# A hybrid trunk step on one core: the odd diagonal's products behind the last level, column-group stages side by side, and the last down block by thirds of the tokens

## The diff under test

Three things. First, the products of odd tokens are formed in a GpSimd stage of their own at the last level, after TensorE has used the level of pairs; TensorE waits for them there, and the counter `s_ke` counts eight instead of seven per head. Second, the table of slots is changed so that stages whose matmuls write groups of 32 output rows stand beside each other. Third, the last down block runs through the tokens by thirds (k = 8 * third + channel group), the squares, sums, gains, transposes and stores of the first two row tiles are put between the pieces of the later thirds, VectorE takes the second third's gains from ScalarE, and the pairs of end banks change from three in turn to the list `PAIR`.

```diff
           ("taps_k", 24), ("silu_k", 25), ("decay_load", 25), ("interq_load", 25), ("vs1", 26), ("vsum", 27)],
-    "A": [("decay", 1), ("ada_load0", 2), ("alpha_hi", 3), ("scores", 6), ("keys", 6), ("interq", 8), ("vs0", 8), ("alpha_lo", 9),
-          ("masked", 12), ("ada0", 13), ("chunk0", 13), ("chunk1", 13), ("chunk2", 13), ("ada_load1", 13), ("vs1", 14), ("vsum", 15),
+    "A": [("decay", 1), ("ada_load0", 2), ("alpha_hi", 3), ("scores", 8), ("keys", 8), ("vs0", 8), ("interq", 8), ("alpha_lo", 9),
+          ("masked", 12), ("chunk0", 13), ("chunk1", 13), ("chunk2", 13), ("ada_load1", 13), ("ada0", 14), ("vs1", 14), ("vsum", 15),
           ("chunk3", 15), ("chunk4", 19), ("chunk5", 19), ("ada1", 21), ("chunk6", 21), ("chunk7", 21), ("sample_out", 23),
           ("ada_load2", 24), ("samples0", 27), ("samples1", 29), ("ada2", 31), ("alpha", 31), ("ada_load3", 32), ("sums", 36),
           ("gate0", 36), ("level0_k", 38), ("ada3", 40), ("level0", 40), ("norm", 40), ("level1_k", 41), ("level1", 45), ("adas", 46),
           ("turn0", 46), ("level2_k", 46), ("level2", 47), ("gate1", 47), ("turn1", 47)],
     "B": [("ada_load0", 3), ("conv_q", 7), ("taps_q", 8), ("vs0", 8), ("silu_q", 10), ("ada0", 14), ("level3", 14), ("vs1", 14),
-          ("vsum", 15), ("ada_load1", 15), ("level4", 16), ("level5", 20), ("level6", 22), ("ada1", 22), ("conv_k", 24),
-          ("level7", 26), ("taps_k", 26), ("ada_load2", 27), ("masked", 30), ("keys", 30), ("silu_k", 31), ("chunk0", 31),
-          ("chunk1", 32), ("chunk2", 33), ("gate_r0", 33), ("decay_load", 33), ("chunk3", 34), ("chunk4", 35), ("gate0", 35),
-          ("ada2", 35), ("chunk5", 36), ("ada_load3", 36), ("chunk6", 37), ("chunk7", 38), ("sample_out", 39), ("interq_load", 39),
-          ("samples0", 40), ("samples1", 42), ("ada3", 42), ("norm", 43), ("gate_r1", 44), ("turn0", 46), ("adas", 47), ("gate1", 47),
-          ("turn1", 47)],
-    "L": [("ada_load0", 2), ("level3", 2), ("level4", 4), ("ada0", 5), ("level5_k", 6), ("level5", 6), ("gate_r0", 7),
-          ("ada_load1", 8), ("level6_k", 8), ("level6", 8), ("level7", 10), ("ada1", 11), ("keys", 12), ("masked", 13),
-          ("chunk0", 13), ("chunk1", 13), ("ada_load2", 14), ("chunk2", 14), ("gate0", 14), ("chunk3", 15), ("chunk4", 15),
+          ("ada_load1", 15), ("vsum", 16), ("level4", 16), ("level5", 20), ("level6", 22), ("ada1", 22), ("conv_k", 24),
+          ("level7", 26), ("taps_k", 26), ("ada_load2", 26), ("masked", 30), ("keys", 30), ("ada2", 30), ("silu_k", 31),
+          ("chunk0", 31), ("ada_load3", 31), ("chunk1", 32), ("chunk2", 33), ("gate_r0", 33), ("decay_load", 33), ("chunk3", 34),
+          ("chunk4", 35), ("gate0", 35), ("chunk5", 36), ("chunk6", 37), ("chunk7", 38), ("ada3", 39), ("sample_out", 39),
+          ("interq_load", 39), ("samples0", 40), ("samples1", 42), ("norm", 43), ("gate_r1", 44), ("turn0", 46), ("adas", 47),
+          ("gate1", 47), ("turn1", 47)],
+    "L": [("ada_load0", 2), ("level3", 2), ("level4", 4), ("level5_k", 6), ("ada0", 6), ("level5", 6), ("gate_r0", 7),
+          ("ada_load1", 7), ("level6_k", 8), ("level6", 8), ("level7", 10), ("keys", 12), ("ada1", 12), ("masked", 13),
+          ("chunk0", 13), ("chunk1", 13), ("ada_load2", 13), ("chunk2", 14), ("gate0", 14), ("chunk3", 15), ("chunk4", 15),
           ("chunk5", 16), ("chunk6", 16), ("chunk7", 17), ("ada2", 18), ("ada_load3", 18), ("sample_out", 18), ("gate_r1", 18),
           ("samples0", 19), ("norm", 19), ("ada3", 20), ("samples1", 21), ("adas", 22), ("turn0", 22), ("gate1", 23), ("turn1", 23)],
 }
...
                             pe.wait_ge(s_qe, i * (NL - 1) + (l + 1))
-                            pe.wait_ge(s_ke, i * (NL - 1) + (l + 1))
+                            pe.wait_ge(s_ke, i * NL + (l + 1))
 
                             if l == PAIRS:
                                 for b in range(2):
...
+                            pe.wait_ge(s_ke, i * NL + NL)
                             full(pe.matmul(use(n)[:, :], g.ones[:, :], halves(KD[:, 0:SEQ], PAIRS, 1), start=True, stop=True))
                             bank = use(n + 1)
...
@@ -1468,11 +1469,14 @@
                         else:
                             wl = level_window(w, l - 1)
                             wait_use(pool, wl, i, USE[wl][f"level{l - 1}"] + USES[f"level{l - 1}"] - 1)
-                        if l == PAIRS:
-                            pool.tensor_tensor(halves(KD[:, 0:T], l, 1), halves(Q[1][:, :], l, 1), halves(K[1][:, :], l, 1), ALU.mult)
                         pool.wait_ge(s_E, i * NL + (l + 1))
                         top = T if LEVELS[l] <= SLEN // 2 else SEQ
                         pool.tensor_tensor(halves(KD[:, 0:top], l, 0), halves(K[1][:, 0:top], l, 0), halves(TB[:, 0:top], l, 0),
+                                           ALU.mult).then_inc(s_ke, 1)
+                    elif name == f"level{NL - 1}":
+
+                        wait_use(pool, w, i, USE[w][f"level{PAIRS}"] + USES[f"level{PAIRS}"] - 1)
+                        pool.tensor_tensor(halves(KD[:, 0:T], PAIRS, 1), halves(Q[1][:, :], PAIRS, 1), halves(K[1][:, :], PAIRS, 1),
                                            ALU.mult).then_inc(s_ke, 1)
                     elif name == "masked":
                         wait_read(pool, w, i, "keys")
...
                 banks = [ring[(eighth + k) % 8] for k in range(PIECES[step[0]])]
                 eighth += PIECES[step[0]]
+            elif step == ("down", NBLK - 1):
+                banks = [4, 5, 0, 1, 2, 3, 6, 7] + [0, 1, 2, 3] * 4
             elif step[0] == "down":
...
+            elif kind == "down" and pl.last:
+                e.wait_ge(s_piece, pl.full(k) + 1)
             elif kind == "down":
                 nh, r = k // 12, k % 12
...
+        PAIR = (0, 0, 0, 1, 2, 0, 1, 2, 0)
+        PAIR_BEFORE = {t: max([x for x in range(t) if PAIR[x] == PAIR[t]], default=None) for t in range(NT)}
         DONE_WITH = ((0, 1), (2, 3, 4), (5, 6, 7, 8))
         third = lambda t: min((t * P + P - 1) // PC, NPC - 1)
         PARTS = [(0, 512), (512, 512), (SEQ, NS)]
...
@@ -2258,8 +2268,44 @@
                         tile3(pl, t)
                 elif kind == "seven":
                     seven(b, pl)
+                elif kind == "down" and pl.last:
+                    last_down(b, pl)
                 elif kind == "down":
                     down(b, pl)
+
+            def last_down(b, pl):
+
+                def half_piece(k, f):
+
+                    c, n = divmod(k, KC)
+                    bnk, turns = pl.piece(k)
+                    if f == 0:
+                        wait(pe, s_pf[bnk], turns)
+                    s, _, before = pl.half(2 * (n // 4) + f)
+                    pe.wait_ge(s_lo, before + 1)
+                    c0, w = span(c)
+                    for m, (x, y) in enumerate(((Wh, Ah), (Wh, Al), (Wl, Ah))):
+                        last = pe.matmul(g.ps[bnk][:, 0:w], x(s)[:, n % 4, :], y[:, f, c0:c0 + w],
+                                         start=(f == 0 and m == 0), stop=(f == 1 and m == 2))
+                    if f:
+                        last.then_inc(s_piece, 1)
+                pe.wait_ge(s_al, acts(2 * b + 1))
+                for k in range(KC):
+                    half_piece(k, 0)
+                pe.wait_ge(s_al, acts(2 * b + 2))
+                for k in range(KC):
+                    half_piece(k, 1)
+                for k in range(KC, NPC * KC):
+                    half_piece(k, 0)
+                    half_piece(k, 1)
+                    if k == KC + 4:
+                        turn(0)
+                    if k == KC + 6:
+                        mean_squares(0)
+                    if k == 2 * KC + 3:
+                        turn(1)
+                    if k == 2 * KC + 5:
+                        mean_squares(1)
 
             def down(b, pl):
...
                 pe.transpose(MISC[2][0:H * NCOND, 0:P], g.nout[:, :], g.ident[:, :]).then_inc(s_co, 1)
-            run(pe, step)
-
             lastp = Place("down", NBLK - 1)
 
             def mean_squares(c):
 
                 pe.wait_ge(s_fm, c + 1)
                 if c < 2:
-                    bnk, turns = lastp.piece(22 + c)
+                    bnk, turns = lastp.piece(6 + c)
                     pe.wait_ge(s_pf[bnk], turns + 1)
...
 
                 n = P if t < NC else NS
-                pe.wait_ge(s_fs, 3 * (KC - 1) + third(t) + 1)
-                if t >= NE:
-                    pe.wait_ge(s_fo, t - NE + 1)
-                    pe.wait_ge(s_smh, t - NE + 2)
+                pe.wait_ge(s_fs, KC * (third(t) + 1))
+                if PAIR_BEFORE[t] is not None:
+                    pe.wait_ge(s_fo, PAIR_BEFORE[t] + 1)
+                    pe.wait_ge(s_smh, PAIR_BEFORE[t] + 2)
                 else:
-                    for k in (16 + 2 * t, 17 + 2 * t):
+                    for k in {0: (0, 1), 1: (20, 21), 2: (22, 23)}[PAIR[t]]:
                         bnk, turns = lastp.piece(k)
```

(140 more changed lines are left out.)

## What the kernel has to compute

```python
qb, kb = z's columns, (T, 4 heads, 128);  la = log_sigmoid(lr @ w_alpha + b_alpha) / 16   # per channel
def _gla(q, k, v, la, S0):              # chunk by chunk
    b = cumsum(la)
    decay = exp(where(mask, b[t] - b[s], -inf))
    A = einsum('bhtd,bhsd,bhtsd->bhts', qc, kc, decay)
    o = A @ v + (q * exp(b)) @ S
    S_new = exp(bL) * S + (k * exp(bL - b)).T @ v
...
ffn = (silu(h2 @ w_ffn_gate) * (h2 @ w_ffn_up)) @ w_ffn_down
x = x + gate2 * ffn
y = x * rsqrt(mean(x * x) + EPS) * g_final         # all tokens: 1024 of the prompt, 32 of the samples
```

## Where the time went without the edit

| what | before |
| --- | --- |
| time, median of 3 runs | 1879.31 us (1876.95 to 1883.66) |
| the profiled execution's own time | 1879.22 us |
| its span in the profile | 1877.0 us |
| TensorE matmul busy | 1833.1 us (98%) |
| TensorE weight loads busy (they overlap matmuls) | 1744.7 us (93%) |
| VectorE, ScalarE, GpSimd busy | 1058.7, 683.1, 726.8 us (56%, 36%, 39%) |
| chain that ended last | TensorE 85%, VectorE 5%, issue 4%, GpSimd 3%, ScalarE 1%, DMA 1% |
| granted TensorE clock, mean | 0.995 of full speed |

### One profiled run, no edit

One profiled execution on the slowest core, in us unless ns is written; L12 is line 12 of the kernel. 1 busy time (PEld: TensorE's weight loads), 2 busy tenths in 40 slices (PEclk: granted clock), 3 DMA queues, 4 the chain that ended last, 5 costly groups with the idle time before them and its releaser, 6 DMA issues.

```text
span 1877.0 us, 35889 instructions
## 1 busy us (share of the span) xinstructions
PE 1833.1 (98%) x14443; PEld 1744.7 (93%) x14443; DVE 1058.7 (56%) x1886; ACT 683.1 (36%) x1401; POOL 726.8 (39%) x631
## 2 busy tenths in 40 slices
PE   7899999999999999999999999999999999999998
PEld 4898998989989999899988999989999999999998
DVE  6741644405454145542374688886675666566656
ACT  4533423334333242332445544232223222322327
POOL 4222332213233232322252864244445444444545
PEclk8999999999999999999999999999999999999999
DMA  9231222322223222223241742111112011111212
GB/s 322 102 98 57 76 86 68 117 63 76 86 57 106 84 77 63 80 71 113 82 138 61 230 131 68 51 45 32 59 47 63 29 57 57 54 38 46 68 46 93
DMA packets 182636, 154.78 MB, mean 82 GB/s; under 512 B 10324, under 2 KB 163092, under 8 KB 181960
## 3 DMA queue, kind: packets, MB, share of 16 engines
q1 hardware_dynamic: 182170, 152.27, 26.6%
q10 hardware_dynamic: 302, 0.22, 0.0%
HBM read 130.96 MB, written 21.50 MB: 81 GB/s over the span
## 4 chain that ended last, share of the span: by engine, by line
PE 85%; DVE 5%; issue 4%; POOL 3%; ACT 1%; DMA 1%; SPq 0%; ACTq 0%; DVEq 0%; POOLq 0%
PE bank L1013 27%; PE bank L2308 20%; PE bank L2277 12%; PE bank L1035 10%; PE bank L2175 2%; PE bank L1181 2%; PE bank L1183 1%; PE bank L1186 1%; PE bank L2142 1%; PE bank L1224 1%; POOL mix L1494 1%; DVE y_rows L2922 1%; PE bank L1160 1%; POOL f_lo L2607 1%; PE bank L1213 1%
## 5 line engine op out<-in xcount | busy, mean ns | idle before, releaser
L1440 POOL TENSOR_TENSOR w_lo<-w_raw,w_hi 128x512 fp32r<-128x512 f32 x128 | 189.3, 1479 | 577.0 <-ACT w_hi L1239 577.0
L1013 PE MATMUL bank<-h_hi,w_hi 128*128 128x352 f32 x1152 | 246.6, 336 | 0.3 <-ACT w_hi L1239 0.3
L1013 PE MATMUL bank<-h_hi,w_lo 128*128 128x352 f32 x1152 | 233.8, 324 | 1.3 <-POOL w_lo L1440 1.3
L1013 PE MATMUL bank<-h_lo,w_hi 128*128 128x352 f32 x1152 | 233.0, 324 | 0.0
L2607 POOL TENSOR_TENSOR f_lo<-w_raw,f_hi 128x512 fp32r<-128x512 f32 x107 | 144.3, 1354 | 195.6 <-ACT f_hi L2372 195.6
L1013 PEld LDWEIGHTS bank<-h_hi,w_hi 128*128 128x128 f32 x1152 | 190.9, 188 | 14.0 <-issue 10.8
L2607 POOL TENSOR_TENSOR w_lo<-w_raw,w_hi 128x512 fp32r<-128x512 f32 x107 | 144.2, 1353 | 152.1 <-ACT w_hi L2372 152.1
L1013 PEld LDWEIGHTS bank<-h_hi,w_lo 128*128 128x128 f32 x1152 | 193.4, 188 | 3.2 <-POOL w_lo L1440 3.2
L1013 PEld LDWEIGHTS bank<-h_lo,w_hi 128*128 128x128 f32 x1152 | 193.6, 188 | 0.0
L2956 DVE SCALAR_TENSOR_TENSOR x_t<-bank,ada,x_t 128x352 f32<-128x352 f32 (+1 forms) x288 | 155.9, 567 | 56.0 <-PE bank L2277 39.1
L1239 ACT ACTIVATE w_hi<-w_raw 128x512 fp32r<-128x512 f32 x128 | 80.2, 627 | 113.0 <-PE bank L1013 73.8
(11 more groups left out here) (546 smaller groups left out, 4124.6 us busy)
## 6 DMA issues: line engine op xcount, KB each, us to landing
w_raw<-in_w_in SPq DMA_DIRECT2D x128, 256.0 KB, 3.0
w_ada_tile<-in_w_ada SPq DMA_DIRECT2D x32, 512.0 KB, 4.4
w_raw<-in_w_out SPq DMA_DIRECT2D x48, 256.0 KB, 2.9
w_raw<-in_w_ffn_gate SPq DMA_DIRECT2D x44, 256.0 KB, 3.0
w_raw<-in_w_ffn_up SPq DMA_DIRECT2D x44, 256.0 KB, 3.0
w_raw<-in_w_ffn_down SPq DMA_DIRECT2D x44, 256.0 KB, 2.8
w_ada_ring<-in_w_ada SPq DMA_DIRECT2D x10, 512.0 KB, 9.4
x_scratch<-x_turned_rows SPq DMA_DIRECT2D x1, 4224.0 KB, 16.3
```

Of the source, the lines that this page charges most:

```text
L1013: last = pe.matmul(g.ps[b][:, 0:n], x[:, s, k, :], y[:, 4 * h + k, c0:c0 + n], start=(h == 0 and k == 0 and m == 0), stop=(h == 1 and k == ...
L1440: pool.tensor_tensor(Wl[:, s], raw[:, r], Wh[:, s].bitcast(F32), ALU.subtract).then_inc(s_lo, 1)
```

## A guess before measuring

TensorE, busy for 98% of the span, was taken to bound the kernel nearly everywhere. Odd products 5.5, column groups 2 and tail 2.5 summed to 10 us, from 1879.3 to 1869.5 us; range 1863.5 to 1876.5.

## Measured

The edit saved 0.59% of the run time.

The changed kernel takes 1869.13 us (median; 1867.10 to 1870.51) against 1879.9 us before (four runs; the first three of them gave the 1879.31 of the page before): ratio 0.9941, 95% interval 0.9927 to 0.9955, 10.8 us less. The prediction was 1869.5 us (its three terms, taken from 1879.3, make 1869.3). The total came out; two of its three terms did not, and that their errors cancel is luck.

The account below looks back on a forecast made before the run.

Parts of the forecast that it names:

- the odd products: Level of pairs: taking GpSimd's first product out of the chain removes nearly all of 6.5 us of TensorE idling; counted 5.5 us.
- the table: Column groups: the new slot table puts some stages of 32-column matmuls next to each other, saving about 2 us.
- the thirds: Tail: two of nine tiles are transposed, scaled and stored under the last down block's matmuls, winning 2.5 us.
- the 1.4 us of the last head: TensorE's idle time before the level of pairs in another head than the three with 5.1 us, counted in the 6.5 us.
- five or six gaps: Small gaps before matmuls on 32 columns, 0.45 us each before line 1160, estimated saved by the new table: about 2 us.
- about 5 us off the storing: Tail: with two of nine tiles stored under the matmuls, about 5 us less storing at the end.
- The stream was to grow by 2.5 us: Last down block: two tiles' transposes and sums of squares enter the matmul stream and delay its end by about 2.5 us.
- that danger: Last block: VectorE, taking on gains, sums and halves of tiles, falls behind and starves TensorE of free banks.
- The strongest way to the other side: VectorE falls behind in the last block, starving TensorE of free banks, while moved stages open new waits: about 1885 us.

## Review

### Why the time was right and its terms were not

The main cause of the 10.8 us is in the mixers, 3.6 us in each of three heads: 2.2 us by the new order of stages in the slot table and 1.45 us by forming GpSimd's products of odd tokens later. The last down block by thirds took 2.4 us of it back. With the old table put back the kernel took 1876.94 us, with the odd products formed ahead again 1873.97, with the old last block 1866.77, against 1869.13 for the whole change. The prediction hit the time by luck: it had 5.5, 2 and 2.5 us for the odd products, the table and the thirds, and by the times they were worth 4.8, 7.8 and -2.4.

- *GpSimd's first product delays TensorE at the level of pairs (the seventh of the eight levels of the GLA scores); taking it out saves 5.5 us.* The mechanism was right: with the product back in front TensorE waits 1.7 us in each of three heads again. The size was too large: 4.4 us in three heads. The prediction also counted the 1.4 us of the last head, though the row of waits itself named VectorE's queries there, not GpSimd's keys, as what came last. They were not won: that head's stretch from its alpha stage (which dates the heads) to the pairs is 61.9 us before and 61.8 after. In the other heads VectorE's queries keep 0.3 us of the wait, so less than the product's 1.78 us was to be had.

- *Stages of 32 columns put next to each other save five or six gaps, 2 us.* This is the term that was furthest off: the table saves 6.5 us in three heads and 7.8 us by the times. Two things were missed. First, the prediction held that with TensorE busy for 98% only its idle stretches and the tail can be won, and so took the price from the idle time listed before one line (6.7 us at 15 starts), which is the same after. What a change of width costs is seen between matmuls instead. Before, an ada stage (16 matmuls of 32 columns for the conditioning vector) stood in each of three heads between a chunk's last full-width matmul and a projection matmul:

```profile
561.53 0.59 PE L1186 MATMUL bank<-state,q_decayed 128*128 128x256 f32 x2
562.05 0.65 PE L1224 MATMUL bank<-w_ada_tile,c_t 128*32 128x128 f32 x16
562.63 0.91 PE L1013 MATMUL bank<-h_hi,w_hi 128*128 128x352 f32 x4
```

It starts 309 ns after the chunk's last matmul, where a projection matmul starts after 28. Over the mixers, the entry behind a projection matmul takes 248 to 257 ns where the next projection matmul would start after 160; leaving for full width takes 202 ns behind an ada matmul, where a neighbour of 32 columns starts after 90. After the change the same stage stands behind the keys' last matmuls, which are of 32 columns too, and starts 89 ns after the last of them:

```profile
539.61 0.42 PE L1076 MATMUL bank<-identity,temp_b 128*32 128x128 f32 x8
539.85 0.62 PE L1225 MATMUL bank<-w_ada_tile,c_t 128*32 128x128 f32 x16
540.40 0.91 PE L1013 MATMUL bank<-h_hi,w_hi 128*128 128x352 f32 x4
```

None of this is listed as a wait: the engine counts as busy. One head has nine such changes fewer (45 between full width and 32 columns before, 36 after), 35 in the whole mixers, where the prediction counted five or six gaps. The Trainium skill, page "TensorEngine Tiling (Array Packing)", section "Key Properties", says that "Changing tiling mode (not just tile) drains the TensorE"; the trace agrees as far as the starts show it, which come 0.09 to 0.28 us later on entry and 0.11 on leaving. Second, one wait in each of three heads stood in the view of waits before the change and was not priced: an ada stage right behind the second samples stage waited for VectorE to read a bank. Before:

```profile
PE bank L1224 <- DVE sample_state L1699: 1.9, 3, 0.6
```

```profile
582.93 0.71 PE L1205 MATMUL bank<-v_b,temp_b 32*128 32x256 f32 x8
584.29 0.64 PE L1224 MATMUL bank<-w_ada_tile,c_t 128*32 128x128 f32 x16 [0.65 <-DVE sample_state L1699]
```

The stage starts 1.02 us behind the samples' last matmul, where a projection matmul starts after 0.30. The new table puts it ahead of the samples, and the wait is gone; with the old table put back it returns. Per head the 2.2 us are 0.7 of this difference and 1.45 of changes of width, 1.45 / 9 = 0.16 us for each of nine; the split rests on the traces, as no run moved one without the other.

- *By thirds the stores start earlier, the stream grows by 2.5 us, and 2.5 us are won.* The sign was wrong: alone on the kernel before, the thirds made it slower, by 2.3 us (ratio 1.0012, 1.0002 to 1.0022). Both sizes behind it were off by a factor of two. The prediction took about 5 us off the storing; the part behind the last down matmul went from 18.9 to 16.6 us, 2.3. In both kernels the first of the stores left for the end starts 5.0 us behind that matmul; from there to the end nine stores took 13.9 us before and seven took 11.6 after, so a tile stored earlier gave 1.15 us (an estimate: tails of the same code differ by 1.0 to 1.5 us). The stream was to grow by 2.5 us and grew by 5.2: two tiles' transposes and the sums are about 2.7 us of it, and the rest is in the intervals ahead of them. VectorE makes two of these as waits, 0.6 and 0.8 us, since it carries the additions, the second third's gains, a sum and the left halves of the rows. The prediction named that danger and gave it to the other side. With the gains on ScalarE the kernel took 1867.14 us: the waits go, and the thirds come out about even with the old block (1866.77).

- *The strongest way to the other side: VectorE starves TensorE in the last block and moved stages open new waits, 1885 us.* VectorE did fall behind in the last block, at a cost of about 2 us; no moved stage opened a new wait in the mixers.

### What to carry to other kernels

Before pricing a move in an engine's order, look at the intervals between starts and not only at the listed idle time: nine changes fewer between full width and 32 columns gave 1.45 us in each of three heads, as much as the wait that the trace named gave, and none of it was idle time. A row of waits names who came last; a wait is to be counted for a change only where that is the engine that the change relieves. Work put under a saturated TensorE is not free when it needs TensorE itself: two tiles turned early gave 2.3 us at the end and cost 5.2 in the stream.

### What the runs showed of the hardware

TensorE's granted clock fell to half (2.4 to 1.2 GHz) for stretches of a few us (3.4 in the rows below) behind waits, and not at the same places in every execution of the same code. In the profile after it did so in the last head, after an idle stretch of 1.8 us (granted clock: the number ahead of the DMA share):

```profile
965.00:968.20 3.20, 1.41 (x80) 1.14 (x69) 1.15 (x1) 0.28 (x1) 1.95 (x2) 1.00 0.81 231
968.20:971.60 3.40, 3.40 (x14) 3.40 (x13) 3.36 (x5) 1.29 (x2) 1.82 (x1) 0.50 0.29 89
971.60:975.00 3.40, 3.40 (x83) 3.14 (x82) 3.37 (x4) 0.63 (x1) 1.39 (x2) 1.00 0.02 5
```

In that stretch projection matmuls start 293 ns apart instead of 160. With the old last block, the same mixer code ran through this place at full clock and waited 1.4 us longer at the pairs instead, so the mixers took 964.0 against 964.2 us. Where no wait behind it takes the loss up, such a stretch costs about 1.5 us: one in the second down block of the profile before makes up most of the 1.6 us by which the output projection and the SwiGLU blocks up to the last down block took longer before (800.0 against 798.4), and one in the mixers of the kernel with the thirds alone goes with 977.8 us, where the same mixer code took 976.1 without it.

The length of the tail, from the end of the last down matmul, follows the stores more than the clock. By thirds it was 14.7 us with the old table and 16.2 in the changed kernel, which has a stretch at half clock among its transposes; but with the old place of the odd products it was 16.2 without such a stretch, and with the gains on ScalarE 14.9 with one. What differs most between the changed kernel and those with one part put back, along the chain that ended last, is the store that frees the last tile's buffer: 6.03 us in the changed kernel, 6.04 with the old odd products, 4.07 with the old table. Differences of 1 or 2 us between two profiles are to be looked up in these two places first.
